# Reordering inside a prefill pass of an eight-core RWKV-7 and convolution layer: half-width first FFN products, GLU units ahead of the scores, moved weight loads, swapped norm steps, projections ahead of the decays

## The chip, the cores and the metric

The kernel runs on all 8 cores of one Trainium2 chip (trn2). Each core works alone, on its own prompt and its own 16 sample sequences; there is no traffic between cores. The time is device microseconds of the slowest core. Engines: TensorE (PE; PEld is its weight load), VectorE (DVE), ScalarE (ACT), GpSimd (POOL) and SyncE (SP). The DMAs of this kernel are issued from GpSimd (software queue q0 in the DMA views) and from SyncE (hardware queue q1).

## The reference

One layer of a hybrid decoder, bf16 products, for 8 prompts of 2048 rows and 128 sample sequences of 4 rows, D = 1024:

```python
h = rms_norm(x)
P = h @ w_in          # GLU value | GLU gate | r | k | v | decay, iclr, gate loras | gate A | gate B
A = swish(layer_norm(causal_conv31(glu_value * sigmoid(glu_gate)))) @ w_conv_out
# token shift: every r, k, v and lora column is p + (previous row's p - p) * mu
decay = exp(-exp(w_log));  a = sigmoid(iclr)                 # from the loras
s_t = s * decay - (s kk) (kk*a)^T + v k^T;  y_t = s_t r       # per head, 16 heads of 64
B = ((group_norm(y) + bonus) * g) @ w_rwkv_out
x = x + rms_norm((sigmoid(gA) * A + sigmoid(gB) * B) @ w_out)
x = x + rms_norm(relu(rms_norm(x) @ w_ff_up)**2 @ w_ff_down)
```

The outputs are both groups' y, and the last convolution rows, shift rows and states of each.

## The kernel before

**Tiling.** A core's prompt is worked in four passes (`NPASS`) of 512 rows. Activations stand channels first: 8 chunks `kc` of 128 channels by 512 columns. Pass 0 also carries the core's 64 sample rows, as columns 512 to 575 (`segs`). Each engine has a program of its own (`pe_program`, `act_program`, `dve_program`, `pool_program`, `sp_program`) written out by hand; they meet only through semaphores (`done` increments one, `on` gives what to wait for). So each engine's order is the order of its program, and a wait holds all that stands behind it on that engine.

**Stages of a pass.** `decays`: 16 matmuls of the loras and 16 sigmoids on ScalarE. `elem`: for each channel chunk the r, k and v projections (`proj`; 8 matmuls into one bank of PSUM, which ScalarE and VectorE mix with the previous row), then the elementwise chain (line 956 begins it on ScalarE); `proj(p, 0, 0..2)` are the first three. `wkv`: the delta rule in chunks of 64 rows, in the order of `chunk_order`: S scores (lines 525 and 1338), I levels of the triangular inverse, RX, RU, RY the recurrent products and outputs, T transposes. In between stand dense units ("dense"): a GLU or gate projection of 128 channels, 8 matmuls on line 477 (D), which ScalarE and VectorE empty some steps later (E). Then `group_norm` of the wkv output: GpSimd casts a chunk to `ybf` (line 1706), TensorE takes a mean (line 730) that VectorE subtracts (line 1405), ScalarE squares (`square`, line 1071), TensorE takes the variance, and ScalarE forms the deviation (`deviation`, Ln and Exp, line 1081), by which VectorE multiplies (line 1409). In passes 1 to 3 the depthwise convolution (`conv`, 32 matmuls of 512 columns for a chunk, line 799) alternates with it. Then `ro`, `gatea`, `co` (output projection of wkv, gate A, output projection of the convolution), `wout` with both norms by blocks of 128 rows (M product, N norm, T transpose into `h2T`), `up` and `down`.

**Transfers.** GpSimd issues the weights of the projections into a ring of six slots in SBUF (`load`, line 1586; 1024 KB for a wide one), the FFN weights into four slots (`load_ffn`, line 1595) and a filter set of 512 KB for each convolution chunk (`taps`, line 1670, three slots). SyncE makes the shifted copies of the convolution's input (staging: `SH<-xu`, line 1829; four transfers of 135.5 KB for two chunks, two slots): those of the third and fourth pair wait until chunk 1, or chunk 3, has been convolved. In passes 1 to 3 GpSimd issues filters 0 to 2 and behind them both weights of `ro` at dense unit 20, the first weight of `gatea` right after the wkv stage, and filter kc + 1 behind the cast of chunk kc, where it waits until chunk kc - 2 has been convolved.

Of the kernel before, what the change touches and what calls it, by code (L numbers as in the profile page):

```python
# [96 lines left out]
def _glu_units(i):  # L97

    return [("glu", i + x, oc) for oc in range(4) for x in range(2)]
# [104 lines left out]
def emit(nc, values):  # L204
# [129 lines left out]
    hbs = several(22784, 4, D, BF16)  # L334
# [50 lines left out]
    def wkv_order(p):  # L385
# [3 lines left out]
        for step in chunk_order(p):  # L389
            if step[0] == "dense":  # L390
                for _ in range(step[1]):
                    yield "D", k, 0
                    due.append([k, 1])
                    k += 1
                continue
# [9 lines left out]
    def chunk_order(p):  # L405

        n = 9 if p == 0 else 8
        yield "S", 0, 0
        for t in range(10):
# [4 lines left out]
            if p > 0: yield "dense", 1, 0  # L414
# [4 lines left out]
            if (1 <= t <= 8) if p == 0 else not 2 <= t <= 7: yield "dense", 1, 0  # L419
# [3 lines left out]
            if p > 0: yield "dense", 1, 0  # L423
            if r: yield "RY", t - 2, 0

    def wout_order(p):


        for step in ("M0", "M1", "N0", "M2", "N1", "T0", "M3", "T1", "N2") + (("M4",) if p == 0 else ()) + ("T2", "N3", "T3") + (("N4", "T4") if p == 0 else ()):
            yield step[0], int(step[1])  # L430
# [10 lines left out]
    def pe_program():  # L441
# [62 lines left out]
        def elem(p):  # L504
            for kp_ in range(3):
                proj(p, 0, kp_)
            for kc in range(KC):
# [307 lines left out]
        def wout(p):  # L815
            for step, b in wout_order(p):
# [9 lines left out]
                elif step == "T":  # L826
# [4 lines left out]
                    m.then_inc(*done("pe.h2T", p, b))  # L831

# [11 lines left out]
        def up(p):  # L844
            for b in range(nblk(p)):
                q.wait_ge(*on("act.h2T", p, b))
            for i in range(8):
                up_part(p, i, range(len(segs(p))))
# [26 lines left out]
        for p in range(NPASS):  # L875
            decays(p)
# [21 lines left out]
    def act_program():  # L898
# [45 lines left out]
        def elem(p):  # L944
# [3 lines left out]
            for kp_ in range(3):  # L948
                proj(p, 0, kp_)
            for kc in range(KC):  # L950
# [198 lines left out]
        def normconv(p):  # L1149
            for kc in range(KC + 1):  # L1150
                if kc < KC:
                    square(p, kc)
                if kc > 0:
                    deviation(p, kc - 1)
                    if p > 0:
                        conv(p, kc - 1)
# [22 lines left out]
        def wout(p):  # L1179
            for step, b in wout_order(p):  # L1180
# [12 lines left out]
                elif step == "T":  # L1193
                    q.wait_ge(*on("pe.h2T", p, b))
                    A.copy(out=h2T[:, :, b * 128: b * 128 + r], in_=bfv(BANK[("h2T", p, b)]).rearrange("p (k c) -> p k c", k=KC)[:, :, 0:r]).then_inc(*done("act.h2T", p, b))  # L1195

        taken = {}

# [14 lines left out]
        def up(p):  # L1213
# [3 lines left out]
            for i in range(8):  # L1217
                if p + 1 < NPASS and i in NORM_AT:
                    norm_block(p + 1, NORM_AT[i])
                up_part(p, i, range(len(segs(p))))  # L1220
# [17 lines left out]
        for p in range(NPASS):  # L1238
            decays(p)
# [13 lines left out]
    def dve_program():  # L1253
# [245 lines left out]
        def wout(p):  # L1499
            q.wait_ge(*on("dma.gain1", 1, p))  # L1500
            q.wait_ge(*on("dma.gain0", 2, p))
            for step, b in wout_order(p):
# [6 lines left out]
                elif step == "N":  # L1509
                    rstd(r, st[0:r, so + 5:so + 6], ("x1", p, b))  # L1510
                    V.scalar_tensor_tensor(out=hbs[b % 4][0:r, :], in0=X1[0:r, b, :], scalar=st[0:r, so + 5:so + 6], in1=gain[0][0:r, :], op0=ALU.mult, op1=ALU.mult).then_inc(*done("dve.h2", p, b))  # L1511

# [8 lines left out]
        def up(p):  # L1521
            for i in range(8):
                if p + 1 < NPASS and i in NORM_AT:
                    norm_block(p + 1, NORM_AT[i])
                up_part(p, i, range(len(segs(p))))
# [400 lines left out]
```

## Time and profile before

| what | value |
|---|---|
| runs | 2204.39, 2209.23, 2351.82 us; median 2209.23 |
| profiled execution | 2216.42 us; span of its slowest core, core 2, 2215.4 us |
| cores of that execution | 2182.7 to 2215.4 us, mean granted clock of TensorE 0.904 to 0.909 |
| busy share of core 2 | PE 77%, ACT 46%, DVE 45%, POOL 22% |
| chain that ended last | PE 53%, DVE 14%, ACT 11%, issue 11%, DMA 7% |
| pass 0, group norm, 360 to 402 | PE busy 14.6 of 42.0, granted clock 0.50 |
| pass 1, elem, 700 to 785 | PE busy 54.8 of 85.0, granted clock 0.84 |
| pass 1, wkv, 785 to 936 | PE busy 121.0 of 151.0, 0.94 |
| pass 1, convolution, 939.6 to 994.8 | PE busy 42.8 of 55.2, 0.87 |
| pass 1, ro, gatea, co, 994.8 to 1038 | PE busy 43.2 of 43.2, 0.94 |
| pass 1, wout with norms, 1038 to 1079.3 | PE busy 21.4 of 41.3, 0.79 |
| pass 1, up, 1079.3 to 1138 | PE busy 58.7 of 58.7, 0.97 |
| pass 1, down, 1138 to 1197 | PE busy 59.0 of 59.0, 1.00 |

Times are in microseconds from the start of the span. The lines of pass 1 come from the view of windows; pass 2 lies about 501 us later, and pass 3 starts near 1700. A granted clock of 1 is 2.4 GHz. PE's busy time is that of its matmuls; an engine's share is a mean over stages with different limits.

### The profile page before, as it was taken

The page shows a single profiled execution, that of the slowest core. Times are in us where ns is not written, and L with a number is a line of the kernel's source. Part 1 is how long each engine was busy: PE and PEld are TensorE (multiplying, and loading weights), DVE is VectorE, ACT ScalarE, POOL GpSimd, SP SyncE. Part 2 cuts the span into 40 slices and gives each one's busy share as a digit, 9 for nine tenths or more (in the row PEclk, how much of TensorE's full clock was granted, in tenths as well). Part 3 has the DMA queues.
Part 4 walks back from the last instruction along what each step waited for, and adds up shares of the span by engine and source line. Part 5 has one row for each costly group of instructions (what it writes and reads, how often), then busy time and mean ns, then how long its engine had stood idle before and what let it go on. Part 6 is the DMA issues. An engine that isn't in the chain of part 4 may idle for free.

```text
span 2215.4 us, 54187 instructions; the slowest of 8 cores (2182.7 to 2215.4 us)
## 1 busy us (share of the span) xinstructions
PE 1716.3 (77%) x21400; PEld 921.3 (42%) x21400; DVE 1006.6 (45%) x1485; ACT 1010.0 (46%) x2134; POOL 485.8 (22%) x579
## 2 busy tenths in 40 slices
PE   4857675686998677779799667779799767769698
PEld 1436642343543245534343245534344245524243
DVE  2885425234423954343432964344433864335331
ACT  5846523443425644453435644453435644434331
POOL 1541141014000511113110521113110521112300
PEclk9879887798999889989899989999899989989799
DMA  7330168667784423457696323367696323275585
GB/s 146 58 58 8 38 121 154 134 151 125 149 146 109 77 40 60 75 125 135 136 174 149 68 48 60 66 130 137 131 176 136 67 50 60 47 154 116 105 146 121
DMA packets 89702, 232.04 MB, mean 105 GB/s; under 512 B 40112, under 2 KB 54448, under 8 KB 74063
## 3 DMA queue, kind: packets, MB, share of 16 engines
q0 software_dynamic: 33840, 171.39, 45.3%
q1 hardware_dynamic: 55615, 57.18, 8.9%
q8 instruction: 176, 2.88, 0.5%
q14 instruction: 71, 0.58, 0.1%
HBM read 375.26 MB, written 15.27 MB: 176 GB/s over the span
## 4 chain that ended last, share of the span: by engine, by line
PE 53%; DVE 14%; ACT 11%; issue 11%; DMA 7%; POOL 2%; SPq 1%; DVEq 0%; ACTq 0%; POOLq 0%
PE psall L477 16%; PE psall L841 11%; PE psall L865 10%; DMA SH<-xu 3%; DMA wball<-w_wide 2%; PE psall L554 2%; PE psall L574 2%; PE psall L525 2%; PE psall L799 2%; PE psall L824 1%; DVE SH L1307 1%; DVE SH L1511 1%; DVE SH L1318 1%; DVE SH L1322 1%; DVE SH L1411 1%
## 5 line engine op out<-in xcount | busy, mean ns | idle before, releaser
L477 PE MATMUL psall<-hT,wball 128*128 128x512 bf16 (+2 forms) x2320 | 476.2, 363 | 4.6 <-issue 1.7
L477 PEld LDWEIGHTS psall<-hT,wball 128*128 128x128 bf16 x2320 | 202.3, 102 | 242.1 <-issue 61.2
L841 PE MATMUL psall<-SH 128*128 128x512 bf16 (+1 forms) x1280 | 239.3, 350 | 5.4 <-ACT SH L1195 5.4
L865 PE MATMUL psall<-SH 128*128 128x512 bf16 (+1 forms) x1088 | 237.5, 379 | 0.0
L1352 DVE TENSOR_TENSOR SH<-psall,SH 128x512 bf16<-128x512 f32 x161 | 106.6, 688 | 188.8 <-ACT SH L992 175.0
L841 PEld LDWEIGHTS psall<-SH 128*128 128x128 bf16 x1280 | 109.7, 100 | 130.6 <-issue 17.1
L865 PEld LDWEIGHTS psall<-SH 128*128 128x128 bf16 (+1 forms) x1088 | 106.0, 99 | 130.1 <-issue 5.9
L799 PE MATMUL psall<-SH 128*64 128x512 bf16 x1024 | 128.1, 406 | 33.3 <-DMA SH<-xu 26.8
L1519 DVE TENSOR_TENSOR SH<-psall,SH 128x512 bf16<-128x512 f32 (+1 forms) x160 | 91.7, 595 | 131.8 <-ACT SH L1208 131.8
L1208 ACT ACTIVATE SH<-psall 128x512 f32<-128x512 f32 (+1 forms) x160 | 80.1, 521 | 140.7 <-PE psall L841 138.8
L995 ACT CAST SH<-psall 128x512 bf16<-128x512 f32 x161 | 95.8, 603 | 74.6 <-PE psall L554 74.5
L477 PE MATMUL psall<-SH,wball 128*128 128x512 bf16 (+1 forms) x640 | 121.6, 353 | 1.1 <-DVE SH L1415 1.1
L554 PE MATMUL psall<-SH 64*64 64x64 bf16 x4128 | 97.2, 197 | 25.8 <-issue 11.7
L1595 POOL DMA_DIRECT2D SH<-w_wide x64 | 34.2, 537 | 367.2 <-PE psall L841 262.3
L1534 DVE TENSOR_TENSOR SH<-psall,gain 128x512 f32<-128x512 f32 (+1 forms) x34 | 23.4, 688 | 198.9 <-ACT SH L1229 198.9
L1259 DVE SCALAR_TENSOR_TENSOR SH<-psall,pneg,SH 128x512 bf16<-128x512 f32 (+1 forms) x104 | 76.9, 740 | 73.1 <-ACT plast L910 72.9
L525 PE MATMUL psall<-SH 64*64 64x128 bf16 x1056 | 47.0, 232 | 78.8 <-DVE SH L1289 43.4
L1229 ACT ACTIVATE SH<-psall 128x512 f32<-128x512 f32 (+1 forms) x34 | 20.1, 592 | 191.1 <-PE psall L865 191.1
L799 PEld LDWEIGHTS psall<-SH 128*64 128x64 bf16 x1024 | 61.6, 116 | 94.8 <-issue 54.9
L554 PEld LDWEIGHTS psall<-SH 64*64 64x64 bf16 x4128 | 85.9, 113 | 36.0 <-issue 35.0
L992 ACT CAST SH<-psall 128x512 bf16<-128x512 f32 x96 | 57.7, 601 | 81.1 <-PE psall L574 81.1
L1338 DVE TENSOR_TENSOR SH<-psall,cstb_sb 128x512 bf16<-128x512 f32 x132 | 84.7, 683 | 16.5 <-PE psall L525 16.0
(224 smaller groups left out, 3050.2 us busy)
## 6 DMA issues: line engine op xcount, KB each, us to landing
SH<-w_wide POOLq DMA_DIRECT2D x64, 1024.0 KB, 11.7
wball<-w_wide POOLq DMA_DIRECT2D x56, 1024.0 KB, 9.1
wball<-w_narrow POOLq DMA_DIRECT2D x52, 512.0 KB, 10.3
SH<-taps POOLq DMA_DIRECT2D x32, 512.0 KB, 7.9
xu<-x_p SPq DMA_DIRECT2D x22, 512.0 KB, 6.6
SH<-xu SPq DMA_DIRECT2D x64, 135.5 KB, 7.2
gain<-gains SPq DMA_DIRECT2D x16, 512.0 KB, 6.6
y_p<-SH SPq DMA_DIRECT2D x16, 512.0 KB, 2.7
```

The lines of the kernel that those rows point to most:

```text
L477: m = P.matmul(psb[bs[si]][:, 0:c1 - c0], lhsT=w[:, k, oc * 128:(oc + 1) * 128], rhs=rhs[:, k, c0:c1], start=(k == 0), stop=(k == nk - 1))
L525: m = P.matmul(psb[kb[n]][hs, (kc - k0) * 128:(kc - k0 + 1) * 128], lhsT=src[hs, kc, tcol(ci)], rhs=QR[hs, kc, ci, :], start=True, stop=True)
L554: m = P.matmul(psb[k][hs, kc * 64:(kc + 1) * 64], lhsT=lhs[hs, kc, :], rhs=rhs[hs, kc, :], start=True, stop=True)
L799: m = P.matmul(psb[k][cq * 64:cq * 64 + 64, 0:512], lhsT=Dt[kc % 3][:, g * 2 + cq, :], rhs=U4[kc // 2 % 2][:, kc % 2, cq, 2 * g:2 * g + 51 ...
L841: m = P.matmul(psb[k][:, 0:c1 - c0], lhsT=w[:, kc, oc * 128:(oc + 1) * 128], rhs=h2T[:, kc, c0:c1], start=(kc == 0), stop=(kc == KC - 1))
L865: m = P.matmul(psb[ks[b]][0:r, :], lhsT=aT[:, fg * 8 + f, b * 128:b * 128 + r], rhs=w[:, f, :], start=(fg == 0 and f == 0), stop=(fg == 3 ...
L995: A.copy(out=AA[ci % 3][(lev + 1) % 2], in_=psb[BANK[("a2", p, ci, lev)]][:]).then_inc(*done("act.AA", p, ci, lev + 1))
L1208: A.activation(out=rtmp[oc % 2][:, c0:c1], in_=psb[BANK[("up", p, i, oc, si)]][:, 0:c1 - c0], func=AF.Relu).then_inc(*done("act.relu", p, ...
L1259: V.scalar_tensor_tensor(out=dst[:, 0:512], in0=pv[:, 0:512], scalar=omu(rc), in1=a[:, 0:512], op0=ALU.mult, op1=ALU.add).then_inc(*done(" ...
L1338: V.tensor_tensor(out=dst[ci % 4][:, k0:k0 + 4, :], in0=pv.rearrange("p (k q) -> p k q", k=4), in1=bc_mid(mk, 4), op=ALU.mult).then_inc(*d ...
L1352: V.tensor_tensor(out=zof(ci, lev), in0=zz, in1=zof(ci, lev - 1), op=ALU.add).then_inc(*done("dve.ZZ", p, ci, lev))
L1519: V.tensor_tensor(out=aT[:, i * 4 + oc, c0:c1], in0=psb[BANK[("up", p, i, oc, si)]][:, 0:c1 - c0], in1=rtmp[oc % 2][:, c0:c1], op=ALU.mult ...
```

## The change

Five places change; all arithmetic stays the same.

1. `elem` begins with the three projections of chunk 0; `decays(p)` follows them, on TensorE and on ScalarE, in every pass (before, `decays` came first).
2. In passes 1 to 3 four dense units (both GLU weights' channels 0 and 1) run ahead of the first scores and are emptied right there. The first two steps of the chunk loop give up four units, step 8 one, and three of those of step 9 go behind the last output step. The units' order now takes two channels of one weight, then two of the other; the samples of pass 0 follow this order too.
3. In passes 1 to 3 GpSimd issues the two weights of `ro` behind the casts of chunks 3 and 5, and the first weight of `gatea` behind that of chunk 7, in the loop of the group norm; before, they stood at dense unit 20 and right behind the wkv stage.
4. ScalarE does `deviation(kc - 1)` before `square(kc)`.
5. In passes 1 to 3 the first two weight tiles of `up` are multiplied with columns 0 to 255 (blocks 0 and 1) within `wout`, behind N2 and N3, and with columns 256 to 511 within `up`. ScalarE's relu and VectorE's square follow in the same halves. The buffers `hbs` move, since `aT` is now written while they are in use.

```diff
 def _glu_units(i):
-    return [("glu", i + x, oc) for oc in range(4) for x in range(2)]
+    return [("glu", i + x, oc + y) for oc in (0, 2) for x in range(2) for y in range(2)]
...
-    hbs = several(22784, 4, D, BF16)
+    hbs = [at(o, D, BF16) for o in (93184, 95232, 131584, 133632)]
...
         for step in chunk_order(p):
             if step[0] == "dense":
...
+                if step[2]:
+                    for e, _ in due:
+                        yield "E", e, 0
+                    due = []
                 continue
...
     def chunk_order(p):
         n = 9 if p == 0 else 8
+        if p > 0: yield "dense", 4, 1
         yield "S", 0, 0
         for t in range(10):
...
-            if p > 0: yield "dense", 1, 0
+            if p > 0 and t >= 2: yield "dense", 1, 0
...
-            if (1 <= t <= 8) if p == 0 else not 2 <= t <= 7: yield "dense", 1, 0
+            if p == 0 and 1 <= t <= 8: yield "dense", 1, 0
...
-            if p > 0: yield "dense", 1, 0
+            if p > 0 and t < 9: yield "dense", 1, 0
             if r: yield "RY", t - 2, 0
+            if p > 0 and t == 9: yield "dense", 3, 0
...
     def wout_order(p):
-        for step in ("M0", "M1", "N0", "M2", "N1", "T0", "M3", "T1", "N2") + (("M4",) if p == 0 else ()) + ("T2", "N3", "T3") + (("N4", "T4") if p == 0 else ()):
+        head = ("M0", "M1", "N0", "M2", "N1", "T0", "M3", "T1", "N2")
+        for step in head + (("M4", "T2", "N3", "T3", "N4", "T4") if p == 0 else ("U0", "T2", "N3", "U1", "T3")):
...
         def elem(p):                                   # TensorE, and ScalarE alike
             for kp_ in range(3):
                 proj(p, 0, kp_)
+            decays(p)
...
+        def up_half(p, i, x):                          # TensorE
+            q.wait_ge(*wready("up", p, i))
+            w, si = wt("up", p, i), ("low", 0)[x]
+            for oc in range(4):
+                k = bank(ALL, ("up", p, i, oc, si), ("dve.aT", p, i, oc, si))
+                for kc in range(KC):
+                    m = P.matmul(psb[k][:, 0:256], lhsT=w[:, kc, oc * 128:(oc + 1) * 128], rhs=h2T[:, kc, x * 256:x * 256 + 256], start=(kc == 0), stop=(kc == KC - 1))
+                m.then_inc(*done("pe.mm", "up", p, i, oc, si))
...
-                up_part(p, i, range(len(segs(p))))     # up(), on TensorE, ScalarE and VectorE
+                if p > 0 and i < 2:
+                    up_half(p, i, 1)
+                else:
+                    up_part(p, i, range(len(segs(p))))
...
         for p in range(NPASS):
-            decays(p)
             elem(p)
...
         def normconv(p):                               # ScalarE
             for kc in range(KC + 1):
+                if kc > 0:
+                    deviation(p, kc - 1)
                 if kc < KC:
                     square(p, kc)
-                if kc > 0:
-                    deviation(p, kc - 1)
-                    if p > 0:
-                        conv(p, kc - 1)
+                if kc > 0 and p > 0:
+                    conv(p, kc - 1)
...
-            behind = {4: [("glu", 1)]} if p == 0 else {8: [("glu", 2), ("glu", 3)], 12: [("gateb", 1)], 20: [("ro", 0), ("ro", 1)]}
+            behind = {4: [("glu", 1)]} if p == 0 else {8: [("glu", 2), ("glu", 3)], 12: [("gateb", 1)]}
...
-            load("gatea", p, 0)                        # GpSimd, behind the wkv stage
             if p == 0:
+                load("gatea", p, 0)
...
                 G.tensor_copy(out=ybf[kc % 2][:, 0:ncol(p)], in_=ych[:, kc, 0:ncol(p)]).then_inc(*done("pool.ybf", p, kc))
                 if p > 0 and 2 <= kc < 7:
                     taps(p, kc + 1)
+                if p > 0 and kc in (3, 5, 7):
+                    load(*{3: ("ro", p, 0), 5: ("ro", p, 1), 7: ("gatea", p, 0)}[kc])
```

## Rows read from the trace of the kernel before

**Rows 1.** Timeline of VectorE, pass 0: start, us, engine, line, operation, tiles, [idle before, releaser].

```profile
372.15 0.76 DVE L1409 TENSOR_TENSOR SH<-SH 128x576 f32<-128x576 f32 x1 [2.25 <-ACT SH L1081]
...
378.19 0.76 DVE L1409 TENSOR_TENSOR SH<-SH 128x576 f32<-128x576 f32 x1 [2.25 <-ACT SH L1081]
```

**Rows 2.** Waits of ScalarE, 53 to 61 us, pass 0: us in total, times, longest.

```profile
ACT SH L909 <- PE psall L477: 2.7, 3, 1.2
```

**Rows 3.** Timeline of all engines, start of pass 2.

```profile
1198.27 1.28 ACT L934 ACT_TABLE_LOAD   x1
...
1199.57 9.35 ACT L934 ACTIVATE SH<-psall,pcolt 128x512 f32<-128x512 f32 x16
...
1202.56 0.11 POOL L1682 MEMSET SH<- 128x8 f32 x1 [35.92 <-DVE SH L1538]
...
1212.92 0.81 ACT L956 ACTIVATE SH<-SH,pneg,pcolt 128x512 f32<-128x512 f32 x1
```

**Rows 4.** Timeline of all engines, end of elem and start of wkv, pass 2.

```profile
1286.13 1.06 PE L525 MATMUL psall<-SH 64*64 64x128 bf16 x16 [10.72 <-DVE SH L1289]
...
1296.62 0.63 PE L525 MATMUL psall<-SH 64*64 64x128 bf16 x16 [2.97 <-ACT junk L1013]
...
1303.02 1.90 PE L477 MATMUL psall<-hT,wball 128*128 128x512 bf16 x8
```

**Rows 5.** Line 1586 within 1276.5 to 1277.4: the second GLU weight's issue at 1276.8.

```profile
DMA to landing us min/median/max: 8.6/8.6/8.6
```

**Rows 6.** DMA view, issues of 917.0 to 923.8: KB each, median us to landing.

```profile
wball<-w_wide POOLq DMA_DIRECT2D x2, 1024.0 KB, 23.0
...
SH<-xu SPq DMA_DIRECT2D x8, 135.5 KB, 21.6
```

**Rows 7.** DMA view, queues, 932.5 to 950: packets, MB, share of 16 engines.

```profile
q0 software_dynamic: 395, 2.85, 92.1%
q1 hardware_dynamic: 402, 0.39, 8.0%
```

**Rows 8.** Timeline of TensorE, convolution of passes 1, 2 and 3.

```profile
938.11 0.38 PE L730 MATMUL psall<-SH,cstb_sb 128*128 128x512 bf16 x1 [4.17 <-POOL SH L1706]
939.64 4.94 PE L799 MATMUL psall<-SH 128*64 128x512 bf16 x32 [1.15 <-DMA SH<-xu]
...
958.34 5.83 PE L799 MATMUL psall<-SH 128*64 128x512 bf16 x32 [7.39 <-DMA SH<-xu]
...
965.28 3.65 PE L799 MATMUL psall<-SH 128*64 128x512 bf16 x32
...
970.05 3.64 PE L799 MATMUL psall<-SH 128*64 128x512 bf16 x32
...
1441.08 0.59 PE L730 MATMUL psall<-SH,cstb_sb 128*128 128x512 bf16 x1 [5.51 <-POOL SH L1706]
...
1445.68 6.20 PE L799 MATMUL psall<-SH 128*64 128x512 bf16 x32 [4.02 <-DMA SH<-xu]
...
1474.97 3.65 PE L799 MATMUL psall<-SH 128*64 128x512 bf16 x32
...
1480.33 3.64 PE L799 MATMUL psall<-SH 128*64 128x512 bf16 x32
...
1960.28 4.92 PE L799 MATMUL psall<-SH 128*64 128x512 bf16 x32 [14.27 <-DMA SH<-xu]
```

**Rows 9.** DMA view, issues of 1456.2 to 1459, pass 2.

```profile
SH<-xu SPq DMA_DIRECT2D x4, 135.5 KB, 8.6
```

**Rows 10.** Timeline of TensorE, wout of pass 1.

```profile
1071.44 1.01 PE L830 MATMUL psall<-cstb_sb,SH 128*128 128x128 bf16 x8 [6.56 <-DVE SH L1511]
1076.80 1.01 PE L830 MATMUL psall<-cstb_sb,SH 128*128 128x128 bf16 x8 [4.35 <-DVE SH L1511]
```

**Rows 11.** Chain of waits in order of time, up of passes 1 and 0: start, us, what.

```profile
1108.97 6.91 PE psall L841 x32
...
597.31 7.84 PE psall L841 x64
```

More of the change, by code:

```diff
@@ L831, in wout @@
                     m.then_inc(*done("pe.h2T", p, b))
+                elif step == "U":
+                    for x in range(2):
+                        q.wait_ge(*on("act.h2T", p, x))
+                    up_half(p, b, 0)
+        def up_half(p, i, x):
[6 more added lines that the diff above has]
+                m.then_inc(*done("pe.mm", "up", p, i, oc, si))
         def up_part(p, i, parts):
@@ L949, in elem @@
                 proj(p, 0, kp_)
+            decays(p)
             for kc in range(KC):
@@ L1195, in wout, with up_half @@
                     A.copy(out=h2T[:, :, b * 128: b * 128 + r], in_=bfv(BANK[("h2T", p, b)]).rearrange("p (k c) -> p k c", k=KC)[:, :, 0:r]).then_inc(*done("act.h2T", p, b))
+                elif step == "U":
+                    up_half(p, b, 0)
         taken = {}
+        def up_half(p, i, x):
+            c0, si = x * 256, ("low", 0)[x]
+            for oc in range(4):
+                q.wait_ge(*on("pe.mm", "up", p, i, oc, si))
+                if (oc % 2, c0) in taken:
+                    q.wait_ge(*on(*taken[oc % 2, c0]))
+                A.activation(out=rtmp[oc % 2][:, c0:c0 + 256], in_=psb[BANK[("up", p, i, oc, si)]][:, 0:256], func=AF.Relu).then_inc(*done("act.relu", p, i, oc, si))
+                taken[oc % 2, c0] = ("dve.aT", p, i, oc, si)
         def up_part(p, i, parts):
@@ L1219, in up @@
                     norm_block(p + 1, NORM_AT[i])
-                up_part(p, i, range(len(segs(p))))
+                if p > 0 and i < 2:
+                    up_half(p, i, 1)
+                else:
+                    up_part(p, i, range(len(segs(p))))
                 if p + 1 < NPASS and i in NORM_AT:
@@ L1238, in act_program @@
         for p in range(NPASS):
-            decays(p)
             elem(p)
@@ L1511, in wout, with up_half @@
                     V.scalar_tensor_tensor(out=hbs[b % 4][0:r, :], in0=X1[0:r, b, :], scalar=st[0:r, so + 5:so + 6], in1=gain[0][0:r, :], op0=ALU.mult, op1=ALU.mult).then_inc(*done("dve.h2", p, b))
+                elif step == "U":
+                    up_half(p, b, 0)
+        def up_half(p, i, x):
+            c0, si = x * 256, ("low", 0)[x]
+            for oc in range(4):
+                q.wait_ge(*on("act.relu", p, i, oc, si))
+                V.tensor_tensor(out=aT[:, i * 4 + oc, c0:c0 + 256], in0=psb[BANK[("up", p, i, oc, si)]][:, 0:256], in1=rtmp[oc % 2][:, c0:c0 + 256], op=ALU.mult).then_inc(*done("dve.aT", p, i, oc, si))
         def up_part(p, i, parts):
@@ L1524, in up @@
                     norm_block(p + 1, NORM_AT[i])
-                up_part(p, i, range(len(segs(p))))
+                if p > 0 and i < 2:
+                    up_half(p, i, 1)
+                else:
+                    up_part(p, i, range(len(segs(p))))
         def down(p):
```

## The prediction

> **What bounds the kernel now.** I read the shares first: the chain that ended last is TensorE for 53% of the span, with VectorE, ScalarE, waits for instruction issue and DMA sharing the rest, so time is lost only where TensorE stands still or runs slowly. The windows by stage (they stand in the table with the times) then show where: of a later pass, the two feed-forward stages have TensorE busy all the time, while the elementwise stage (55 of 85 us), the convolution (43 of 55) and the output projection with its norms (21 of 41) do not. The change touches just these three and the group norm of pass 0. So I went stage by stage through the timeline, one engine at a time, looking at the bracket at the end of a line (idle time before it, and its releaser), and to the DMA views for the convolution. I follow core 2, the slowest; its run took 2216.4 us, and the median shown is 2209.2, a factor of 0.9968.
>
> **(a) Deviation ahead of the square, pass 0.** The group-norm loop has a period of 6.04 us on VectorE, 2.25 of it idle for ScalarE's deviation, which stands in ScalarE's queue behind the next chunk's square [rows 1]. That square waits for VectorE to subtract the next mean, and the deviation behind it waits too. With the order turned the period falls to VectorE's own work plus its short hand-overs, 6.04 - 2.25 = 3.8, say 3.9. Seven steps of 2.1: **-14.7**. If the square then comes late instead, half of it goes; bounds -7 to -15. In passes 1 to 3 the same edit is counted in (e).
>
> **(b) Projections ahead of the decays, pass 0.** ScalarE waits three times, 2.7 us in all, for the first projections, which follow the decays on TensorE [rows 2]. Turned round, the sigmoids cover them: **-2.7**, bounds -2.7 to 0.
>
> **(c) The same in passes 1 to 3.** Now ScalarE loads the sigmoid's table while VectorE is still ending the last pass, runs 16 sigmoids in 9.35, then mixes three projections and begins the first chunk at 1212.92, which is 4.0 after 1199.57 + 9.35 [rows 3]. After the change the mixes stand first. They wait for GpSimd's phase mark, behind the memsets of 1202.56, so to about 1202.8; then three mixes (2.55: the 4.0 less two waits for TensorE of some 0.7, as there are in [rows 2]), the table load 1.28, the sigmoids 9.35: 1215.98, or **+3.1 a pass, +9.2** in all. What was hidden (the table load and 3 us of sigmoids, beside the end of the last pass) loses its cover. Bounds 0 (later chunks catch up) to +5 a pass. On the table load, the trace has the next activation 0.02 us behind a load of 1.28 [rows 3]. The Trainium skill, page "ScalarE: Activation LUTs", section "What ACT_TABLE_LOAD costs", gives 1283 ns for the load and another 1380 ns of drain for each switch; the load agrees, the drain is not to be seen here, and by the page this term would be some 4 us dearer in all, an estimate that I do not take.
>
> **(d) GLU units ahead of the scores, passes 1 to 3.** TensorE stands idle 10.72 us before the first scores, which wait for VectorE, and 2.97 before the next, which wait for a bank that ScalarE frees late [rows 4]. Four units of 1.90 [rows 4] now fill the first gap, as far as their weight is there: the second GLU weight lands 8.6 us after its issue at 1276.8 [rows 5], at 1285.4, so two units hide wholly and two end near 1290.7. The scores start 4.6 later. Against this, 4 x 1.9 = 7.6 leave the first two steps and the 2.97 goes: -6.0 at best. Some of it comes back, since those units filled waits between the levels of the inverse: I take -5, nearer to the sum than to the +1.6 that is left if the removed units were all cover (4.6 - 2.97). **-15** for three passes, bounds -18 to +5. Three units now stand behind the last output step and fill the 4.17 us before the first mean; that is counted next.
>
> **(e) The convolution, passes 1 to 3.** Today both output weights (1 MB each) are issued at the end of wkv together with three filter sets and the first eight staging copies of the convolution's input; the weights take 23.0 to land, the staging 21.6 [rows 6]. GpSimd's queue carries 2.85 MB in 17.5 us, 163 KB/us, with SyncE's queue getting 0.39 MB beside it, 22 KB/us [rows 7]. So the convolution starts late and stalls. The change takes the three loads out of that place: the two output weights go behind the casts of chunks 3 and 5, the gate weight behind that of chunk 7, that is later than now, inside the loop. Gains, from [rows 8]: pass 1, idle of 4.17 before the first mean (units fill it) and 1.15 before the first chunk, 7.39 before the third with its slow rate (5.83 - 3.65 = 2.2), and 1.2 of pace: -16. Pass 2, 5.51 and 4.02, slow rate 6.20 - 3.65 = 2.5, and seven steps that fall from 5.36 (1474.97 to 1480.33) to pass 1's 4.77 (965.28 to 970.05): -16. Pass 3, 14.27 before the first chunk, where SyncE's queue holds the staging behind the store of the final state; that moves up by what (d) gives and the transfers then have no weights beside them, so I count 10 of it, with the pace and the slow rate 6 more: -16. Together **-48**.
>
> The new waits: with the casts running a chunk or two ahead, the first output weight is issued with the filter of chunk 4, when the second staging pair (chunks 4 and 5) starts; the second one with the pair of chunks 6 and 7. A staging pair lands in 8.6 with one filter load beside it [rows 9] and has about two steps, 10.3, to do so: 1.5 to spare. A weight of 1024 KB at 163 KB/us takes 6.3 to 6.4 more. Each pair is then late by 6.4 - 1.5 = 4.9, and its first chunk runs at the slow rate, 2.2: 7.1, twice a pass, 14.2 to 14.5, **+43**. Bounds 0 (both queues are served in turn and the staging slips through) to 20.6 a pass (the gate weight too falls before the last filter). Net of (e): **-5**. Here the Trainium skill speaks: "DMA: Bandwidth & Descriptors", section "Anatomy of one DMA — SWDGE (gpsimd) path", fits 2.0 us plus bytes/436e3 for a transfer. By that a weight would hold the engines only some 2.4 us, an estimate, each wait would be 3.1 and the time 2136; the trace has less than half that rate, so I give it little.
>
> **(f) First products in halves, passes 1 to 3.** TensorE idles 6.56 and 4.35 before the transposes of blocks 2 and 3 [rows 10]; the halves on blocks 0 and 1 need neither. A weight tile's 32 matmuls of 512 columns take 6.91, 0.216 each; 64 that include 64-column ones take 7.84, so those cost 0.029 each [rows 11], and 256 columns lie between at 0.109. Two tiles' second halves then take 64 x 0.109 = 7.0 instead of 13.8, and the first halves, 3.5 each (7.0 at the slow rate), fit in the gaps. New on VectorE and ScalarE: eight products each, queued ahead of the norm of block 3, which must so wait for TensorE's first half. If that norm ends late, block 3's transpose does. **-6.8 to -7 a pass, -21**; bounds -21 to -6.
>
> **Sum.** -14.7 - 2.7 + 9.2 - 15 - 5 - 21 = -49: 2167 in the profiled execution, **2160** at the median.
>
> **Rivals.** *R1, the staging slips through.* SyncE's small transfers pass beside the weights, and (e) keeps its -48: -92 in all, 2124, at the median 2118; with waits of 3 each, 2136. For it: staging moves beside the weights even now [rows 7]. Against: at 22 KB/us, a pair of 542 KB would need 25 us while weights are queued. *R2, the filler is missed.* The units and halves only move TensorE's work: (d) gives +1.6 instead of -5, as the inverse's levels now wait uncovered, and (f) -2 instead of -7, as block 3's norm waits behind the half products: -49 + 20 + 15 = -14, 2195 at the median, 2175 to 2180 if one of the two fails. For it: both rest on gaps with a chain behind them. *R3, slower.* One mechanism, the staging kept behind all that GpSimd's queue holds: chunk 4 then waits for the first output weight, two filters and the second weight (19.2), chunk 6 for a filter and the gate weight (9.6), with 4.4 of slow rate: 33 a pass. The rest of the sum is -92, so it turns slower from 31 a pass: -92 + 100 = +8, 2217 at the median. Against: 22 KB/us beside full queues says that they are served in turn. *R4, it doesn't do what it says.* The loads are moved later, not sooner, and what the first chunks gain the later ones give back, as do the rest: 2185 to 2209.
>
> **How the numbers follow.** Forecast (2145 to 2178, by the ends of (c) and half of those of (d) to (f)) 0.45; R1 (2112 to 2136) 0.25, of which 0.05 at the skill's rate; R2 (2175 to 2195) 0.20; R3 0.05; R4 0.05. The range leaves out R3, R4's upper part and the upper end of R2: 2112 to 2192. Two per cent, about what a measurement of this kernel tells from no change, is 2165: below it lie R1 and 0.6 of the forecast, 0.25 + 0.27 = 0.52. Slower by over 2% would be 2253, beyond even R3: 0.02. Within: 0.46.
>
> **What would show it.** (a) VectorE's 2.25 gone from the loop of pass 0. (c) First mix of a later pass behind the memsets, the table load behind the mixes, the first chunk 3 us later. (d) Four units before the first scores, no 2.97 behind them. (e) No idle time ahead of chunks 0 and 2, and 5 ahead of chunks 4 and 6, released by the staging. (f) Transposes of blocks 2 and 3 without idle time before them, and 3.5 us for each second half. The forecast fails most easily in (e): if the waits at chunks 4 and 6 are not there, it is too slow by 40; if the whole queue holds them, too fast by as much.

## The result and the profile after

The changed kernel takes 2169.5 us (median of 4 runs) against 2206.8 for the kernel before, measured beside it: a ratio of 0.9836, with a 95% interval from 0.9801 to 0.9871. By the ratio that is 36 us saved, or 1.6%, where 49 were forecast; 2169.5 lies in the forecast's own range of 2145 to 2178. The prediction had given 0.52 to a gain of over 2% and 0.46 to a change within 2%. Medians can contain disturbed runs, which the ratios leave out, so the experiments below go by ratios.

For the account I cut each core's trace into stretches, at the first or last instruction of a kind, and took the median over the eight cores. Change of each stretch, in us, the changed kernel less the one before (the last column adds passes 1 to 3):

| stretch | pass 0 | pass 1 | pass 2 | pass 3 | 1 to 3 |
|---|---|---|---|---|---|
| end of down (or start) to first elementwise step | -3.5 | +5.2 | +3.8 | +4.5 | +13.5 |
| to the first scores | +0.4 | +5.2 | +3.9 | +3.7 | +12.9 |
| to the last wkv output | -1.1 | -11.0 | -6.5 | -9.3 | -26.9 |
| to the first convolution | -12.8 | -0.2 | +1.1 | -1.1 | -0.2 |
| convolution, all chunks | -3.6 | -1.0 | +2.4 | +4.6 | +6.0 |
| to the first wout product | 0.0 | -0.4 | -0.9 | -0.2 | -1.5 |
| to the last transpose | +2.4 | -0.8 | -2.4 | -1.2 | -4.5 |
| to down | +0.9 | -8.0 | -7.2 | -7.9 | -23.1 |
| down | 0.0 | 0.0 | 0.0 | 0.0 | 0.0 |

A stretch that an experiment leaves alone still differs by some us between two runs: the one to the last wkv output is 5.7 shorter over passes 1 to 3 in u_halves, which changes nothing there.

All rows below are of core 2, the core of the rows of before; where another core differs, the text says so. The timeline of VectorE in pass 0 answers to [rows 1]:

```profile
369.58 0.75 DVE L1446 TENSOR_TENSOR SH<-SH 128x576 f32<-128x576 f32 x1
...
373.49 0.75 DVE L1446 TENSOR_TENSOR SH<-SH 128x576 f32<-128x576 f32 x1
```

No idle time stands before the multiplication, and the period is 3.91 instead of 6.04.

The timeline of all engines at the start of pass 2 answers to [rows 3]; the elementwise stage begins with the last line.

```profile
1170.99 0.13 POOL L1731 MEMSET SH<- 128x16 f32 x1
1171.26 0.19 ACT L930 COPY SH<-plast 128x1 f32<-128x1 f32 x1 [4.85 <-POOL SH L1731]
...
1173.85 1.28 ACT L957 ACT_TABLE_LOAD   x1
1175.14 9.36 ACT L957 ACTIVATE SH<-psall,pcolt 128x512 f32<-128x512 f32 x16
...
1184.28 0.93 ACT L980 ACTIVATE SH<-SH,pneg,pcolt 128x512 f32<-128x512 f32 x1
```

ScalarE stands idle for 4.85 us, until GpSimd's memsets; then come mixes of 2.59, the load and the sigmoids. The next activation follows the load's end by 0.01 us. The Trainium skill ("ScalarE: Activation LUTs", "What ACT_TABLE_LOAD costs") adds a drain of 1380 ns to each switch; here, as before, none shows between the load and its user, nor, here, ahead of the load, which follows the last mix by 0.02 us.

The timeline of TensorE at the start of wkv, pass 2, answers to [rows 4]:

```profile
1247.61 5.93 PE L484 MATMUL psall<-hT,wball 128*128 128x512 bf16 x16 [0.72 <-DMA wball<-w_wide]
1256.42 4.96 PE L484 MATMUL psall<-hT,wball 128*128 128x512 bf16 x16 [2.87 <-DMA wball<-w_wide]
1261.30 0.64 PE L533 MATMUL psall<-SH 64*64 64x128 bf16 x16
1261.77 0.41 PE L531 MATMUL psall<-SH 64*64 64x64 bf16 x16
1262.02 0.61 PE L533 MATMUL psall<-SH 64*64 64x128 bf16 x16
```

The four units stand where the 10.72 us of idle time were; the second pair waits 2.87 for its weight, and the scores run without a break behind them.

The timeline of TensorE in the convolution, pass 1, then pass 3, answers to [rows 8]:

```profile
920.05 3.65 PE L807 MATMUL psall<-SH 128*64 128x512 bf16 x32
...
929.28 3.65 PE L807 MATMUL psall<-SH 128*64 128x512 bf16 x32
...
946.57 6.29 PE L807 MATMUL psall<-SH 128*64 128x512 bf16 x32 [7.70 <-DMA SH<-xu]
...
958.74 3.65 PE L807 MATMUL psall<-SH 128*64 128x512 bf16 x32
...
1914.60 5.28 PE L807 MATMUL psall<-SH 128*64 128x512 bf16 x32 [11.16 <-DMA SH<-xu]
...
1942.99 6.42 PE L807 MATMUL psall<-SH 128*64 128x512 bf16 x32 [7.95 <-DMA SH<-xu]
```

Chunks 0 and 2 of pass 1 (920.05 and 929.28) no longer wait; chunk 4 does, 7.70, and runs slowly (6.29 instead of 3.65); chunk 6 (958.74) does not. In pass 2 chunk 4 waits 7.28 and then takes 6.16. The first chunk of pass 3 still waits 11.16.

Core 2 is at the upper end: over all cores and passes chunk 4 waits 2.8 to 8.3, with a median of 6.3. Chunk 6 waits on core 1 alone, 1.5 in pass 1 and 9.2 in pass 2.

The DMA view of the issues of 927.9 to 930.5, the moment when chunk 4's staging starts, answers to [rows 9]:

```profile
wball<-w_wide POOLq DMA_DIRECT2D x1, 1024.0 KB, 14.2
SH<-xu SPq DMA_DIRECT2D x4, 135.5 KB, 11.1
```

The weight now stands beside the staging. In the trace the four staging transfers land at 931.2, 936.9, 943.5 and 946.3, the last three within 0.4 us behind a filter (936.5), the weight (943.3) and the next filter (946.2). So in this pass they keep pace with the software queue; in pass 3 they land 0.8 to 4.6 behind that queue's last landing. From the first issue to the last landing the four take 18.2.

By the fit of the Trainium skill ("DMA: Bandwidth & Descriptors", "Anatomy of one DMA — SWDGE (gpsimd) path") 1024 KB would take 4.4 us, an estimate; beside the filters and the staging the weight took 14.2.

The timeline of TensorE in wout and up, pass 1, answers to [rows 10]:

```profile
1044.42 3.65 PE L851 MATMUL psall<-SH 128*128 128x256 bf16 x32 [2.27 <-DVE SH L1545]
1048.67 0.61 PE L838 MATMUL psall<-cstb_sb,SH 128*128 128x128 bf16 x8 [0.59 <-DVE SH L1548]
1049.11 3.66 PE L851 MATMUL psall<-SH 128*128 128x256 bf16 x32
1053.82 0.61 PE L838 MATMUL psall<-cstb_sb,SH 128*128 128x128 bf16 x8 [1.05 <-DVE SH L1548]
1055.86 7.15 PE L851 MATMUL psall<-SH 128*128 128x256 bf16 x64 [1.43 <-ACT SH L1219]
1062.85 13.98 PE L862 MATMUL psall<-SH 128*128 128x512 bf16 x64
```

The first halves fill the gaps: 6.56 and 4.35 become 0.59 and 1.05, with 2.27 left ahead of the first half. The second halves of two tiles take 7.15 where two whole tiles take 13.98.

### The profile page after: what moved, and what is told of

Same layout as the page of the kernel before. It is cut to its first block, busy times and chain, and to the rows that moved or that the text cites. A ratio compares the mean times of both kernels' runs of the same rounds, so it can differ in the third digit from the quotient of the medians.

```text
span 2165.6 us, 54513 instructions; the slowest of 8 cores (2140.3 to 2165.6 us)
## 1 busy us (share of the span) xinstructions
PE 1700.5 (79%) x21392; PEld 946.0 (44%) x21592; DVE 1004.7 (46%) x1509; ACT 1014.6 (47%) x2158; POOL 488.4 (23%) x579
## 4 chain that ended last, share of the span: by engine, by line
PE 55%; DVE 12%; issue 12%; ACT 10%; DMA 9%; POOL 1%; SPq 1%; DVEq 0%; ACTq 0%; POOLq 0%
PE psall L484 15%; PE psall L889 10%; PE psall L862 9%; PE psall L807 4%; DMA wball<-w_wide 3%; DMA SH<-xu 3%; PE psall L562 2%; PE psall L533 2%; PE psall L582 2%; PE psall L832 1%; PE psall L851 1%; DVE SH L1344 1%; DVE SH L1355 1%; DVE SH L1296 1%; DVE SH L1375 1%
## 5 line engine op out<-in xcount | busy, mean ns | idle before, releaser
L484 PE MATMUL psall<-hT,wball 128*128 128x512 bf16 (+2 forms) x2213 | 465.7, 367 | 30.7 <-issue 13.3
L889 PE MATMUL psall<-SH 128*128 128x512 bf16 (+1 forms) x1069 | 236.3, 379 | 1.2 <-issue 0.3
L862 PE MATMUL psall<-SH 128*128 128x512 bf16 (+1 forms) x1063 | 188.5, 336 | 2.7 <-ACT SH L1219 1.4
L862 PEld LDWEIGHTS psall<-SH 128*128 128x128 bf16 x1088 | 89.4, 98 | 98.1 <-issue 3.4
L1019 ACT CAST SH<-psall 128x512 bf16<-128x512 f32 x161 | 95.3, 603 | 69.7 <-PE psall L562 69.4
L1582 DVE TENSOR_TENSOR SH<-psall,gain 128x512 f32<-128x512 f32 (+1 forms) x34 | 23.4, 688 | 198.6 <-ACT SH L1267 198.6
L1564 DVE TENSOR_TENSOR SH<-psall,SH 128x512 bf16<-128x512 f32 (+1 forms) x136 | 75.0, 578 | 85.2 <-ACT SH L1243 85.2
L1243 ACT ACTIVATE SH<-psall 128x512 f32<-128x512 f32 (+1 forms) x136 | 65.4, 508 | 101.0 <-PE psall L862 93.6
L1267 ACT ACTIVATE SH<-psall 128x512 f32<-128x512 f32 (+1 forms) x34 | 20.2, 593 | 190.8 <-PE psall L889 190.8
L1694 POOL TENSOR_TENSOR H<-H,SH 128x512 f32<-128x512 f32 x32 | 33.8, 1057 | 261.2 <-DVE Hb L1396 261.2
L1691 POOL TENSOR_TENSOR SH<-SH,cstb_sb 128x512 bf16<-128x512 bf16 x33 | 38.0, 1150 | 229.1 <-DVE SH L1375 229.1
L509 PE MATMUL psall<-SH,cstb_sb 128*128 128x512 bf16 (+1 forms) x72 | 24.0, 409 | 83.4 <-ACT SH L984 66.6
```

Of the source, the lines that this page charges most:

```text
L484: m = P.matmul(psb[bs[si]][:, 0:c1 - c0], lhsT=w[:, k, oc * 128:(oc + 1) * 128], rhs=rhs[:, k, c0:c1], start=(k == 0), stop=(k == nk - 1))
L862: m = P.matmul(psb[k][:, 0:c1 - c0], lhsT=w[:, kc, oc * 128:(oc + 1) * 128], rhs=h2T[:, kc, c0:c1], start=(kc == 0), stop=(kc == KC - 1))
L889: m = P.matmul(psb[ks[b]][0:r, :], lhsT=aT[:, fg * 8 + f, b * 128:b * 128 + r], rhs=w[:, f, :], start=(fg == 0 and f == 0), stop=(fg == 3 ...
L1019: A.copy(out=AA[ci % 3][(lev + 1) % 2], in_=psb[BANK[("a2", p, ci, lev)]][:]).then_inc(*done("act.AA", p, ci, lev + 1))
L1243: A.activation(out=rtmp[oc % 2][:, c0:c1], in_=psb[BANK[("up", p, i, oc, si)]][:, 0:c1 - c0], func=AF.Relu).then_inc(*done("act.relu", p, ...
L1564: V.tensor_tensor(out=aT[:, i * 4 + oc, c0:c1], in0=psb[BANK[("up", p, i, oc, si)]][:, 0:c1 - c0], in1=rtmp[oc % 2][:, c0:c1], op=ALU.mult ...
```

## The experiments

Twelve kernels, each compared with the kernel before in the same session. The first letter tells the kind: u undoes one part of the change, o makes one part alone on the kernel before, q moves a transfer, g undoes half of a part. The column on the right is (ratio less 0.9836) times 2207 us: what a version costs or gains against the changed kernel. The changed kernel's own interval is 8 us to either side and was taken in another session, and each run has an interval of its own (4 to 10 us), so single-figure differences rest on the stretches, again medians over the cores.

| run | ratio to before | 95% interval | against the changed kernel |
|---|---|---|---|
| u_loads | 0.9835 | 0.9791 to 0.9879 | 0 |
| u_decays | 0.9772 | 0.9754 to 0.9790 | -14 |
| u_halves | 0.9918 | 0.9890 to 0.9945 | +18 |
| u_glu | 0.9951 | 0.9915 to 0.9987 | +25 |
| o_dev | 0.9887 | 0.9862 to 0.9913 | (-25 against before) |
| q_early | 0.9714 | 0.9696 to 0.9733 | -27 |
| q_store | 0.9780 | 0.9748 to 0.9812 | -12 |
| best1 | 0.9584 | 0.9559 to 0.9610 | -56 |
| u_dev | 0.9882 | 0.9860 to 0.9904 | +10 |
| q_ro0_5 | 0.9871 | 0.9835 to 0.9906 | +8 |
| g_front | 0.9853 | 0.9829 to 0.9877 | +4 |
| g_tail | 0.9877 | 0.9850 to 0.9904 | +9 |

**u_loads: the weight loads back in their places.**

```diff
-            behind = ... {8: [("glu", 2), ("glu", 3)], 12: [("gateb", 1)]}
+            behind = ... {8: [("glu", 2), ("glu", 3)], 12: [("gateb", 1)], 20: [("ro", 0), ("ro", 1)]}
...
+            load("gatea", p, 0)
             if p == 0:
-                load("gatea", p, 0)
...
-                if p > 0 and kc in (3, 5, 7):
-                    load(*{3: ("ro", p, 0), 5: ("ro", p, 1), 7: ("gatea", p, 0)}[kc])
```

> The changed kernel with its three weight loads back in their old places. In the changed trace chunk 4 of the convolution waits 7.3 to 8.0 us for its staging and then runs at the slow rate (6.2 to 6.4 instead of 3.65), 10.3 a pass, and the stretch from the last wkv output to the end of the convolution is no shorter than before. My theory: what the move gains at the first chunks it gives back at chunk 4, so undoing it brings waits of 5 to 10 us back ahead of the first and third chunks, takes 10 away at chunk 4, and moves the whole by -5 to +15 us (2165 to 2185). Rival, that the moved loads are the main gain of the change: +25 us or more (2195 and above), with 8 to 16 us a pass lost between the last wkv output and the end of the convolution.

The ratio is the same, and the stretches show the exchange: over passes 1 to 3, +11.2 ahead of the first convolution and -15.7 within it (+13.4 and -13.5 on cores 0 to 3 alone). The waits of TensorE, pass 1 (total, times, longest), name it:

```profile
PE psall L807 <- DMA SH<-xu: 9.3, 2, 7.4
PE psall L738 <- POOL SH L1754: 2.1, 1, 2.1
```

The 7.4 stands at chunk 2 instead of chunk 4. My theory holds: the move of the loads gains nothing that can be measured here, to within some 10 us.

**u_decays: decays first in passes 1 to 3.**

```diff
         def elem(p):                     # TensorE, and ScalarE alike
+            if p > 0:
+                decays(p)
             for kp_ in range(3):
                 proj(p, 0, kp_)
-            decays(p)
+            if p == 0:
+                decays(p)
```

> The changed kernel with the decays ahead of the first projections again in passes 1 to 3 only (pass 0 keeps the new order). My theory: the stretch from the end of down to the first elementwise step falls from 19.3 to 14.5 us in each of these passes, and the rest stays: -12 to -14 us, 2156 to 2158. Rival, that the elementwise stage is bound by its later chunks and gives the time back: the next stretch grows by 3 or more a pass, and the whole is within 4 us of the changed kernel.

Measured -14; the first stretch loses 14.5 over three passes, all others 3.6 together. On these passes the edit was a pure loss, and none of it was given back.

**u_halves: no halves in up.**

```diff
-("U0", "T2", "N3", "U1", "T3")
+("T2", "N3", "T3")
...
-                if p > 0 and i < 2:
-                    up_half(p, i, 1)
-                else:
-                    up_part(p, i, range(len(segs(p))))
+                up_part(p, i, range(len(segs(p))))
```

> The changed kernel with the first two up tiles whole again (no U steps). My theory: the first halves fill TensorE's gaps before the transposes of blocks 2 and 3, so without them the stretch from the last transpose to down grows by 7 to 8 us in passes 1 to 3 and the gaps before the transposes come back: +21 to +27 us, 2190 to 2197. Rival, that the gaps went because of earlier weights and a clock that is granted sooner: under +10 us.

The stretches up to the last transpose and up to down grow by 4.8 and 22.4 over three passes; the time by 18, a little under the 21 expected. The timeline of TensorE in wout, pass 1, has the old gaps again:

```profile
1035.05 1.01 PE L838 MATMUL psall<-cstb_sb,SH 128*128 128x128 bf16 x8 [6.62 <-DVE SH L1542]
1040.41 1.01 PE L838 MATMUL psall<-cstb_sb,SH 128*128 128x128 bf16 x8 [4.35 <-DVE SH L1542]
1042.88 29.59 PE L862 MATMUL psall<-SH 128*128 128x512 bf16 x128 [1.46 <-ACT SH L1216]
```

The last line is the first four tiles of `up`: 29.59, where four at the rate of 13.98 for two take 27.96. So without the halves `up` also starts slowly.

**u_glu: dense units in their old order and places.** The edit takes the hunks of `_glu_units` and `chunk_order` back.

> The changed kernel with the dense units in their old order and places. My theory: the scores start 4 us earlier in passes 1 to 3, the stretch from the scores to the last output grows by 9 a pass, and the three units that stood behind the last output no longer fill the gap before the first mean: +12 to +18 us, 2181 to 2188. Rival, that the units merely move TensorE's work and the gain of the wkv stage is from elsewhere: within 5 us of the changed kernel.

+25 by the ratio, more than I expected; the stretches of passes 1 to 3 add up to +20, close to the +18 at the upper end of what was expected. The first scores come 12.5 earlier over three passes, the stretch to the last output grows by 35.9, the one to the first convolution falls by 6.6 and the convolution grows by 4.8.

**o_dev: deviation ahead of the square alone, on the kernel before.** The edit is the hunk of `normconv`.

> The kernel before with one edit alone, deviation ahead of the square. My theory: the loop of pass 0 loses its 2.25 us of idle time a step, about 12 to 15 us, and passes 1 to 3 nothing that counts, since there the loop waits for the convolution's transfers: -11 to -15 us against the kernel before. Rival, that the gain in pass 0 needs the earlier GLU units of the samples or is given back at the convolution of pass 0, which follows and waits for filters: within 5 us of before.

My theory was right in pass 0 (-13.9 ahead of the convolution) and wrong beyond it: the convolution of passes 1 to 3 also falls by 10.5. The timeline of TensorE in the convolution of pass 2 shows why, at a step of 4.76 instead of the 5.36 of [rows 8]:

```profile
1436.69 3.64 PE L799 MATMUL psall<-SH 128*64 128x512 bf16 x32
...
1441.45 3.64 PE L799 MATMUL psall<-SH 128*64 128x512 bf16 x32
```

The loop of the group norm sets the step of the convolution as well. The prediction had this under (e), as pace; the expectation had forgotten it.

**q_early: the first output weight ahead of the casts, the others behind chunk 7.**

```diff
+            for stage, i in ([("ro", 0)] if p > 0 else ()):
+                load(stage, p, i)
             if p == 0:
                 load("gatea", p, 0)
...
-                if p > 0 and kc in (3, 5, 7):
-                    load(*{3: ("ro", p, 0), 5: ("ro", p, 1), 7: ("gatea", p, 0)}[kc])
+                for stage, i in ({7: [("ro", 1), ("gatea", 0)]}.get(kc, ()) if p > 0 else ()):
+                    load(stage, p, i)
```

> The changed kernel with the first output weight issued right before the first cast of the group norm (passes 1 to 3), and the second one and the gate weight both behind the cast of chunk 7. GpSimd's queue is empty there for about 10 us in the changed trace, until the fourth filter. My theory, that a weight in front of a staging pair is what chunk 4 waits for: the 7.3 to 8.0 us and the slow chunk behind them go, some 10 a pass, and nothing waits at chunks 0 to 3 or 6: -25 to -31 us against the changed kernel, 2138 to 2145. Rival, that the pair is late because all of the stage's bytes do not fit (4 MB of filters, 2.2 of staging, 3 of weights): the wait moves to another chunk or to the output products, -10 us or less.

-27: the convolution loses 26.2 over three passes and nothing is given back behind it. In the timeline of TensorE, pass 1, chunks 4 to 7 now follow one another at 4.76, and TensorE stands idle for 0.71 before the output product:

```profile
922.81 3.65 PE L807 MATMUL psall<-SH 128*64 128x512 bf16 x32
...
927.57 3.65 PE L807 MATMUL psall<-SH 128*64 128x512 bf16 x32
...
932.33 3.65 PE L807 MATMUL psall<-SH 128*64 128x512 bf16 x32
...
937.09 3.65 PE L807 MATMUL psall<-SH 128*64 128x512 bf16 x32
...
945.82 13.97 PE L484 MATMUL psall<-SH,wball 128*128 128x512 bf16 x62 [0.71 <-DVE SH L1452]
```

For the four staging transfers of chunks 4 and 5 in pass 1, the view of their line gives, first in the changed kernel and then here:

```profile
DMA to landing us min/median/max: 3.1/11.1/16.2
DMA to landing us min/median/max: 3.0/6.3/6.5
```

Over all cores and passes the four take 13.3 to 18.8 from the first issue to the last landing in the changed kernel (median 16.8), and 6.7 to 11.8 here (median 9.0). No chunk waits more than 1.3 us for its staging, but for chunk 0 of pass 3 (13.49 on core 2), which the final store still holds.

**q_ro0_5: the first output weight behind chunk 5, the others behind chunk 7.**

```diff
-                if p > 0 and kc in (3, 5, 7):
-                    load(*{3: ("ro", p, 0), 5: ("ro", p, 1), 7: ("gatea", p, 0)}[kc])
+                for stage, i in ({5: [("ro", 0)], 7: [("ro", 1), ("gatea", 0)]}.get(kc, ()) if p > 0 else ()):
+                    load(stage, p, i)
```

> The changed kernel with the first output weight behind the cast of chunk 5 instead of chunk 3, and the second one and the gate weight behind that of chunk 7. My theory, that a staging pair is late when a weight is queued ahead of its end: chunk 4 no longer waits, chunk 6 waits 7 to 8 us in its place and then runs at 6.2 instead of 3.65, and the whole is within 4 us of the changed kernel. Rival, that the second pair is late for all of the bytes before it: the wait stays at chunk 4, or is gone from both (-20 us or more).

The wait moves with the weight. On all cores and in all three passes chunk 4 no longer waits, and chunk 6 waits 5.4 to 12.7; its four staging transfers take 15.8 to 23.1 and those of chunk 4 8.0 to 10.6. In the timeline of TensorE, pass 1, chunk 4 (933.68) and chunk 5 run through and chunk 6 waits:

```profile
933.68 3.65 PE L807 MATMUL psall<-SH 128*64 128x512 bf16 x32
...
938.44 3.65 PE L807 MATMUL psall<-SH 128*64 128x512 bf16 x32
...
950.38 6.11 PE L807 MATMUL psall<-SH 128*64 128x512 bf16 x32 [7.11 <-DMA SH<-xu]
```

The stretches differ from the changed kernel's by +5.2 over passes 1 to 3, the time by +8, a little over the 4 expected and inside the intervals. With q_early this settles the cause of the wait: it is the weight queued beside a staging pair, not the sum of the stage's bytes.

**q_store: the final store behind the staging, pass 3.** The edit moves SyncE's wait for the final state and its store from ahead of the gain loads to behind `conv(p)`.

> The changed kernel with the store of the final state moved behind the staging of the convolution on SyncE's queue (last pass only). My theory: the 11.2 us before the first chunk of pass 3 are SyncE's order, not bandwidth, and fall to 1 or 2: -9 to -12 us against the changed kernel, about 2158. Rival, that the staging then competes with the filters and comes late all the same: -3 us or less.

-12; the stretch to the first convolution of pass 3 falls by 12.4, and on core 2 its first chunk no longer waits. The 11.16 of the changed kernel was SyncE's order. The 14.27 of [rows 8] stands at the same place behind the same store; no run moves the store in the kernel before.

**best1: u_decays, q_early and q_store together.**

> The changed kernel with three edits together: decays first again in passes 1 to 3, the weight loads placed as in q_early, and the final store behind the staging. If the three are independent, -14 - 28 - 10 = -52 us against the changed kernel, 2114 to 2122. Rival, that they share a limit (the convolution's transfers): -35 us or less, 2134 and above.

-56, where the three alone make -53: they add up. The kernel takes 0.958 of the time before, 2123.9 us as a median, and beats both kernels.

**u_dev: the square first again, in the changed kernel.** The hunk of `normconv` taken back.

> The changed kernel with the square ahead of the deviation again. The edit alone on the kernel before gave -25 us, 14 of it in pass 0 and the rest in the convolution of passes 1 to 3, where its step fell from 5.36 to 4.76. My theory now: the loop of the group norm sets the step of the convolution too, so undoing it costs 13 in pass 0 and up to 4 a pass later on: +18 to +25 us against the changed kernel. Rival, that in the changed kernel the wait at chunk 4 absorbs the slower step of passes 1 to 3, as the staging comes late anyway: +13 us.

Here the rival was right: +14.6 in pass 0 ahead of the convolution, -2.0 over passes 1 to 3, +10 in all. The wait at chunk 4 absorbs the slower step: in pass 1 of core 2 the chunks come some 5.6 apart and chunk 4 waits 4.41 instead of 7.70.

**g_front and g_tail: one half of the unit move each.**

```diff
 # g_front
-            if p == 0 and 1 <= t <= 8: yield "dense", 1, 0
+            if (1 <= t <= 8) if p == 0 else t >= 8: yield "dense", 1, 0
...
-            if p > 0 and t < 9: yield "dense", 1, 0
+            if p > 0: yield "dense", 1, 0
...
-            if p > 0 and t == 9: yield "dense", 3, 0
 # g_tail
-        if p > 0: yield "dense", 4, 1
...
-            if p > 0 and t >= 2: yield "dense", 1, 0
+            if p > 0: yield "dense", 1, 0
...
-            if p == 0 and 1 <= t <= 8: yield "dense", 1, 0
+            if (1 <= t <= 8) if p == 0 else t < 2: yield "dense", 1, 0
```

> The changed kernel with the four units still ahead of the first scores, but the last steps as before (one unit more in step 8, three in step 9 ahead of the last output, none behind it). Undoing all of the move of the units cost +25 us. My theory: the front is worth two thirds of it, as TensorE stood idle for 10.7 us there: this version is +6 to +10 us against the changed kernel. Rival, that the tail is the gain, as the last output is what the group norm waits for and units ahead of it delay it: +15 us or more.

> The changed kernel without the four units ahead of the scores (the first two steps as before, in the new order of units), but with three units behind the last output. My theory: +15 to +19 us against the changed kernel, with the scores 4 us earlier and the stretch behind them 9 longer. Rival, that the tail is the gain: +8 us or less.

Without the tail passes 1 to 3 are 8.4 longer, without the front 11.0; together that is the 20 of u_glu. The times, +4 and +9, are both below what I expected (+6 to +10, +15 to +19), and the +9 lies next to the rival's +8. So the stretches speak for a gain at both ends, the front a little over half; the times have two thirds, but neither is clear of the changed kernel's own interval, so the split is not settled.

## Why the prediction was right, and where it was not

(a) Pass 0, -14.7: measured -12.8 (o_dev -13.9). VectorE's idle time went as said.

(b) -2.7: -3.5 in that stretch, +0.4 in the next. ScalarE's waits for the first projections are gone; from 40 to 70 us it waits only 0.5, for GpSimd.

(c) +9.2: measured +13.5, and u_decays gives 14.5 back. The mechanism was right, memsets, mixes, load and sigmoids in a row. The size came from pass 2 of core 2, where the stretch had 16.3 us before and has 19.3 now, +3.0 as priced; passes 1 and 3 of that core had 14.4 and 14.9. One row stood for a stretch that varies.

(d) -15: +12.9 and -26.9, together -14.0. The two pairs of units, the wait for the second weight and the later scores (4.3 a pass, forecast 4.6) are as forecast. The 4.6 does not follow from the 1.90 a unit that stands beside it, which gives 3.1 for a pair behind 1285.4; it needs some 2.65 a unit. The pair took 4.96, so the result was near. Two things were not as forecast: the tail, which the working took for mere filler ahead of the first mean, carries part of the gain (8.4 of 19.4 by the stretches), and undoing the move costs 23.4 on the same two stretches and 20 over passes 1 to 3, rather than 14. Where the difference comes from is open; some of it can be the difference between runs, 5.7 for the second of these stretches.

(e) -5: measured +5.8 (-0.2 and +6.0). This is the step that failed: the gains and the new waits were both mis-sized.

The new wait at chunk 4 is there, and it is larger than the 4.9 forecast: 7.3 to 8.0 on core 2, a median of 6.3 over the cores. Part of that is a misreading. The 8.6 of [rows 9] is the median of four single transfers; the four together took 10.9 there, from the first issue to the last landing, and with 10.9 the same sum gives a wait of 7.0. The weight, priced at 6.4, added 7.8 by the medians of the changed kernel and q_early (16.8 against 9.0).

But "twice a pass" failed: chunk 6 does not wait, core 1 apart. Its staging is no quicker (median 16.6); in pass 1 of core 2 it was issued from 937.8 on and landed by 956.3. But the wait at chunk 4 holds the chunks behind it back, and chunk 6 started only at 958.7. In q_ro0_5, where chunk 4 does not wait, chunk 6 does. So the waits and slow chunks cost 31 on core 2, and some 26 by the medians, which is what q_early takes away from the convolution, instead of 43.

The gains in these two stretches then came to some 20, not 48. They were read from core 2 alone: the 7.39 before chunk 2 of pass 1 is the largest of the eight cores, whose median is 3.0. Of the 10 counted in pass 3 only 3 came (14.27 to 11.16), since the store still stood first, and the quicker step of the group norm is absorbed by the new wait (u_dev). The 4.17 and 5.51 ahead of the first mean, 9.7 in all, show in the stretch of (d) if anywhere, since the units that fill them left it; so only the sum of (d) and (e) is firm, -20 forecast and -8 measured. That the errors in gains and waits partly cancel, and leave (e) only 11 dearer, is luck.

(f) -21: measured -4.5 and -23.1, together -27.6, and u_halves +27.2. The halves ran at the full rate (3.65), not the slow one. They did not delay block 3: its transpose comes 5.15 behind block 2's, 5.36 before. What the sum left out is the gain in wout itself (-4.5), and that `up` no longer starts slowly (29.59 against 27.96 in u_halves).

The sum of the stretches is -41 (pass 0 with -17.3), of the times -36, against -49. That the time fell inside the range owes something to luck too: (c) and (e) came out 4 and 11 dearer, (f) 6.6 cheaper. R1's outcome, no wait at chunks 4 and 6, is what q_early brings about: its time is 2141.0, not 2118, since the gains fell short. R2 did not happen: the units and the halves shortened their stages. R3 is refuted: with a weight beside each of two pairs the wait and its slow chunk cost some 9 us a pass (10 on core 2), not 33. R4's first half is true: the loads are later, and alone they gain nothing that can be measured.

## What to carry to other kernels

A load moved out of one rush is only a gain if the place it goes to is empty: look for stretches in which the queue moves nothing, and count what lands beside it there. Where a stage alternates two loops, the slower one's step is everyone's step, until a wait absorbs it; so the same edit can be worth 10 us alone and nothing beside another. Price a stretch from several passes and cores, not from the one row at hand: the 7.39 here was more than twice the median of the cores.

## What the hardware showed beyond this

A wait of TensorE can cost more than its length, through the clock behind it. The windows of core 2, pass 1, in the changed kernel, for the chunk before, the wait at chunk 4, its matmuls and chunk 5 (the granted clock is the first number after POOL's):

```profile
930.00:938.00 8.00, 8.00 (x67) 3.82 (x64) 5.69 (x8) 6.26 (x11) 1.41 (x3) 1.00 0.89 168
938.50:946.50 8.00, 0.38 (x2) 0.00 (x0) 2.88 (x4) 3.42 (x6) 1.42 (x3) 0.70 1.00 199
946.57:952.86 6.29, 6.29 (x33) 3.03 (x34) 0.00 (x0) 0.00 (x0) 0.00 (x0) 0.57 1.01 194
953.98:957.60 3.62, 3.62 (x34) 1.76 (x34) 2.40 (x4) 3.37 (x6) 1.43 (x3) 1.00 0.91 180
```

The clock falls during the wait and stands at 0.57 (near the lower level, 1.2 GHz) for the chunk behind it, which takes 6.29 instead of 3.65; then it is full again. In q_early, where no chunk of that pass waits, it is 1.00 from 900 to 942. So a wait of 7.7 us cost 10.3. The extra does not go with the length of the wait: in [rows 8] a wait of 4.02 stands before a chunk of 6.20 and one of 14.27 before a chunk of 4.92. In pass 2 of the changed kernel chunk 4 waits 2.8 on core 1 and on core 3, and takes 3.65 on the one and 6.6 on the other.

A matmul of 256 columns takes 3.65/32 = 0.114 us, close to the 0.109 interpolated.
